# A hybrid mixer and mixture-of-experts block: the serial stretch between the output projection and the first expert, rearranged

### What does this kernel compute?

```python
def moe(h, p):
    ...
    logits = (t @ p['router_w'] + p['router_b']).astype(jnp.float32)
    top_v, top_i = lax.top_k(logits, TOP_K)
    probs = jax.nn.softmax(top_v, axis=-1)
    gates = jnp.einsum('nk,nke->ne', probs, jax.nn.one_hot(top_i, N_EXPERTS, dtype=probs.dtype)).astype(t.dtype)
    y = jnp.zeros_like(t)
    for e in range(N_EXPERTS):
        gu = t @ p['moe_w_gu'][e] + p['moe_b_gu'][e]
        glu, lin = jnp.split(gu, 2, axis=-1)
        glu = jnp.minimum(glu, SWIGLU_LIMIT)
        lin = jnp.clip(lin, -SWIGLU_LIMIT, SWIGLU_LIMIT)
        act = glu * jax.nn.sigmoid(SWIGLU_ALPHA * glu) * (lin + 1.0)
        y = y + gates[:, e:e + 1] * (act @ p['moe_w_down'][e] + p['moe_b_down'][e])
    return y.reshape(shp)
...
h = modulate(rmsnorm(x, norm2_g), shift2, scale2)   # x after the mixer: 256 tokens x 1024, f32
```

### What does the change do?

Five things are done. The squares are made in two halves, each after its half of the residual, and the ones-product of the first half and the products for `m5` stand between the two halves. ScalarE adds the bias of each of the 8 blocks of `h2T` ahead of its copies of `xk` and `fg`, and signals each block. The router keeps its weights stationary, 32 columns wide, and streams 256 tokens, its eight products spread over four groups of output partitions; the partial sums are copied to SBUF and added by two products with repeated identity columns (`rs`). The first `select_pair` stands right behind the positions, ahead of the gates' transposition and the overflow list. The overflow list's own products move behind `select_pair`'s wait and into the first expert, and the gated bias `bdn` moves behind the first `weigh_tokens`.

```diff
-    t += [("w0", 3, 1), ("w1", 0, 1), ("m5", 1, 1), ("fg", 2, 1), ("n2", 3, 1), ("xk0", 0, 1), ("xk1", 1, 1), ("rt", 2, 1),
-          ("hk0", 3, 1), ("hk1", 0, 1), ("pos", 1, 1), ("gt", 0, 1), ("cnd", 1, 1), ("idx", 2, 1), ("lst", 3, 1)]
+    t += [("w0", 3, 1), ("w1", 0, 1), ("m5", 1, 1), ("fg", 2, 1), ("n2", 3, 1), ("xk0", 0, 1), ("xk1", 1, 1), ("rt", 2, 1), ("rs", 3, 1),
+          ("hk0", 0, 1), ("hk1", 1, 1), ("pos", 3, 1), ("gt", 0, 1), ("cnd", 2, 1), ("idx", 3, 1), ("lst", 2, 1)]
...
+        partial = glu[:, 0:L]
-        sq2 = cat.rearrange("p k t -> p (k t)")
+        sq2 = h2k.rearrange("p a b -> p (a b)")
...
-                    sp.wait_ge(h2_ready, 1)
+                    sp.wait_ge(h2_ready, KD)
...
             R.drained("m5", act.copy(m5r[0:E, :], pair("m5")[0:E, :]))
-            R.arrived(act, "fg")
-            R.drained("fg", act.copy(fgr, pair("fg")))
             R.emptied(act, "n2")
             inverse_root(r2, r2).then_inc(root_ready, 1)
+            for k in range(KD):
+                act.wait_ge(h2_scaled, k + 1)
+                act.activation(h2T[:, k, :], h2T[:, k, :], ACT.Identity, bias=mod[:, 24 + k, 0:1]).then_inc(h2_ready, 1)
             R.arrived(act, "xk0")
             R.drained("xk0", act.copy(xk[:, 0, :], pair("xk0")))
             R.arrived(act, "xk1")
             R.drained("xk1", act.copy(xk[:, 1, :], pair("xk1")))
-            for k in range(KD):
-                act.wait_ge(h2_scaled, k + 1)
-                ins = act.activation(h2T[:, k, :], h2T[:, k, :], ACT.Identity, bias=mod[:, 24 + k, 0:1])
-            ins.then_inc(h2_ready, 1)
+            R.arrived(act, "fg")
+            R.drained("fg", act.copy(fgr, pair("fg")))
...
                 R.drained(f"w{i}", ins)
-            settle()
-            R.emptied(dve, "w1")
-            R.emptied(dve, "w0")
-            dve.tensor_tensor(sq2, flat(xT), flat(xT), ALU.mult).then_inc(squares_ready, 1)
+                settle()
+                R.emptied(dve, f"w{i}")
+                half = flat(xT[:, 4 * i:4 * i + 4, :])
+                dve.tensor_tensor(sq2[:, 4 * L * i:4 * L * i + 4 * L], half, half, ALU.mult).then_inc(squares_ready, 1)
...
-            dve.wait_ge(late_in, 48)
-            R.emptied(dve, "m5")
-            dve.tensor_tensor(bdn[0:E, :], bdn[0:E, :], m5r[0:E, :], ALU.mult).then_inc(bias_gated, 1)
             R.arrived(dve, "rt")
-            R.drained("rt", dve.tensor_tensor(lgt, pair("rt", 64).rearrange("p (a b) -> p a b", a=2), rbb.unsqueeze(1).to_broadcast([P, 2, E]), ALU.add))
-            R.emptied(dve, "rt")
+            R.drained("rt", dve.tensor_copy(partial, pair("rt", L)))
+            R.arrived(dve, "rs")
+            R.drained("rs", dve.tensor_tensor(lgt, pair("rs", 64).rearrange("p (a b) -> p a b", a=2), rbb.unsqueeze(1).to_broadcast([P, 2, E]), ALU.add))
+            R.emptied(dve, "rs")
...
             run(dve.tensor_scalar(spos, spos, -1.0, None, ALU.add))
+            slot_ids = C[:, C_IOTA, :][:, 0:SLOTS]
...
+            select_pair(0)
             R.arrived(dve, "gt")
...
-            R.arrived(dve, "lst")
-            step(dve.tensor_copy(ints[:, 0:1], pair("lst", 1)))
-            step(dve.tensor_copy(ints[:, 8:8 + EXTRA], pair("lst", 64)[:, 16:16 + EXTRA]))
-            dve.wait_ge(zeroed, 2)
-            R.drained("lst", dve.tensor_copy(ibase[:, E:E + EXTRA], pair("lst", 64)[:, 32:32 + EXTRA]))
...
-            select_pair(0)
             weigh_tokens(0, pos_of(0))
+            dve.wait_ge(late_in, 48)
+            R.emptied(dve, "m5")
+            dve.tensor_tensor(bdn[0:E, :], bdn[0:E, :], m5r[0:E, :], ALU.mult).then_inc(bias_gated, 1)
             dve.wait_ge(gathered, 2)
             select_pair(2)
+            R.arrived(dve, "lst")
+            step(dve.tensor_copy(ints[:, 0:1], pair("lst", 1)))
...
-            pe.wait_ge(dg_ready, 1)
-            for x, name in enumerate(("m5", "fg")):
+            def spread_columns(x, name):
+
                 R.claim(pe, name)
                 for k in range(KD):
                     ins = mm(pair(name)[:, k * P:k * P + P], Cb(C_ONE), dg[:, 8 * x + k, :])
...
-            pe.wait_ge(squares_ready, 2)
+            def block_squares(i):
+
+                pe.wait_ge(squares_ready, 2 + i)
+                for k in range(4 * i, 4 * i + 4):
+                    ins = mm(pair("n2", L), Cb(C_ONE), sq2[:, L * k:L * k + L], start=k == 0, stop=k == 7)
+                return ins
+
             R.claim(pe, "n2")
-            for k in range(KD):
-                ins = mm(pair("n2", L), Cb(C_ONE), sq2[:, L * k:L * k + L], start=k == 0, stop=k == 7)
-            R.filled("n2", ins)
+            block_squares(0)
+            pe.wait_ge(dg_ready, 1)
+            spread_columns(0, "m5")
+            R.filled("n2", block_squares(1))
...
             by_token("xk", xT)
+            spread_columns(1, "fg")
             R.claim(pe, "rt")
-            pe.wait_ge(h2_ready, 1)
+            for k in range(KD):
+                pe.wait_ge(h2_ready, k + 1)
+                j = k % 4
+                ins = mm(pair("rt")[32 * j:32 * j + 32, 0:L], rtw[:, k, :], h2T[:, k, :], start=k < 4, stop=k >= 4, skip=True)
+            R.filled("rt", ins)
+            R.emptied(pe, "rt")
+            R.claim(pe, "rs")
             for t in range(2):
-                for k in range(KD):
-                    ins = mm(pair("rt")[:, E * t:E * t + E], h2T[:, k, t * P:t * P + P], rtw[:, k, :], start=k == 0, stop=k == 7)
-            R.filled("rt", ins)
+                ins = mm(pair("rs")[:, E * t:E * t + E], partial[:, t * P:t * P + P], C[:, C_IOTA, 96:128])
+            R.filled("rs", ins)
             by_token("hk", h2T)
...
             R.emptied(pe, "gt")
-            for name in ("cnd", "idx", "lst", "fg", "m5"):
-                R.emptied(pe, name)
-            for name in ("hk0", "hk1"):
+            for name in ("pos", "fg", "m5", "hk0", "hk1"):
                 R.emptied(pe, name)
...
                     select_back(n)
+                    if first:
+                        overflow_list()
...
+            overflow_counts()
             pe.wait_ge(sel_ready, 4)
             gather(0, 2)
+            overflow_places()
             gather(1, 3)
```

More of the change, by code:

```diff
@@ L1071, in extra_expert @@
                 copy_actT(n, 1, PS[:, 0, 0:256])
+            act.wait_ge(sw_ready, 1)
             copy_gathered(0, 1, 0, 2)
@@ L1649, in _, with select_pair @@
             run(dve.tensor_scalar(spos, spos, -1.0, None, ALU.add))
+            slot_ids = C[:, C_IOTA, :][:, 0:SLOTS]
+            def select_pair(first):
+                for i in range(2):
+                    for b in range(2):
+                        ins = dve.tensor_scalar(sel[:, i, SLOTS * b:SLOTS * b + SLOTS], slot_ids, spos[:, i, bass.ds(first + b, 1)], None, ALU.is_equal)
+                        ins.then_inc(sel_ready, 1)
+            select_pair(0)
             R.arrived(dve, "gt")
@@ L1743, in extra_expert @@
                 dve.tensor_tensor(ye, PS[:, 3, :], m5h, ALU.mult).then_inc(ye_ready, 1)
-            select_pair(0)
             weigh_tokens(0, pos_of(0))
+            dve.wait_ge(late_in, 48)
+            R.emptied(dve, "m5")
+            dve.tensor_tensor(bdn[0:E, :], bdn[0:E, :], m5r[0:E, :], ALU.mult).then_inc(bias_gated, 1)
             dve.wait_ge(gathered, 2)
             select_pair(2)
+            R.arrived(dve, "lst")
+            step(dve.tensor_copy(ints[:, 0:1], pair("lst", 1)))
+            step(dve.tensor_copy(ints[:, 8:8 + EXTRA], pair("lst", 64)[:, 16:16 + EXTRA]))
+            dve.wait_ge(zeroed, 2)
+            R.drained("lst", dve.tensor_copy(ibase[:, E:E + EXTRA], pair("lst", 64)[:, 32:32 + EXTRA]))
             LAST = E // GROUP - 1
@@ L2481, in weighted_bias @@
                 if t == 0:
+                    R.emptied(pe, "lst")
                     pe.wait_ge(bias_gated, 1)
+                else:
+                    R.emptied(pe, "idx")
                 for half in range(2):
@@ L2606, in extra_expert, with overflow_counts, overflow_places, overflow_list @@
                 down(n, at)
+            def overflow_counts():
+                pe.wait_ge(mask_ready, 2)
+                R.claim(pe, "cnd")
+                for t in range(2):
+                    ins = mm(pair("cnd")[0:96, 0:1], msk3[:, t, :], C[:, C_ONE, 0:1], start=t == 0, stop=t == 1)
+                R.filled("cnd", ins)
+            def overflow_places():
+                R.claim(pe, "idx")
+                R.emptied(pe, "cnd")
+                R.filled("idx", mm(pair("idx")[0:96, 0:1], C[0:96, C_TX, 0:96], cand[0:96, 0:1]))
+            def overflow_list():
+                R.claim(pe, "lst")
+                pe.wait_ge(onehot_ready, 1)
+                mm(pair("lst")[:, 0:1], C[0:96, C_ONE, :], cand[0:96, 0:1])
+                mm(pair("lst")[:, 16:32], C[0:96, C_IOTA, 64:65].to_broadcast([96, P]), onehot[0:96, :])
+                R.filled("lst", mm(pair("lst")[:, 32:48], C[0:96, C_IOTA, 65:66].to_broadcast([96, P]), onehot[0:96, :]))
```

(2 more changed lines are left out.)

### Where does the old version spend its time?

The page is one execution under the profiler, slowest core; times in us unless marked ns, Lnnn a source line. Parts: engine busy times, 40 slices in busy tenths (PEclk is TensorE's granted clock), DMA queues, the critical chain, the costliest instruction groups (busy, mean ns, idle before and its releaser), DMA issues.

```text
span 1427.6 us, 21531 instructions
## 1 busy us (share of the span) xinstructions
PE 1315.5 (92%) x9114; PEld 627.3 (44%) x9114; DVE 391.5 (27%) x951; ACT 233.1 (16%) x432; POOL 52.4 (4%) x81
## 2 busy tenths in 40 slices
PE   5999999878889699999999999999999899999997
PEld 2555566568788633333333333333333333333332
DVE  0214427855544311211121122112111221112112
ACT  2231212442221310110010010011010011000001
POOL 0001100242100000000000000000000000000000
PEclk9999999989999799999999999999999999999999
DMA  9463520100105689999999999999999999999995
GB/s 390 182 246 131 204 99 1 59 2 3 62 4 214 269 366 427 426 426 427 427 427 427 427 429 428 428 427 428 428 428 427 427 428 428 427 427 429 426 427 225
DMA packets 33472, 453.81 MB, mean 318 GB/s; under 512 B 3744, under 2 KB 4000, under 8 KB 4352
## 3 DMA queue, kind: packets, MB, share of 16 engines
q1 hardware_dynamic: 33408, 452.86, 75.8%
HBM read 451.79 MB, written 1.05 MB: 317 GB/s over the span
## 4 chain that ended last, share of the span: by engine, by line
PE 45%; DMA 17%; DVE 3%; issue 1%; ACT 1%; DVEq 0%; SPq 0%
PE PS L1775 44%; DMA arena<-in_moe_w_gu 17%; PE PS L2539 1%; DVE arena L1697 1%; DVE arena L1703 1%; DVE arena L1700 1%; PE PS L2530 1%; ACT arena L1013 0%; DVE arena L1696 0%; DVE arena L1604 0%; ACT arena L1088 0%; DVE arena L1768 0%; ACT L764 0%; DVEq L262 0%; DVE arena L1632 0%
## 5 line engine op out<-in xcount | busy, mean ns | idle before, releaser
L1775 PE MATMUL PS<-arena 128*64 128x512 f32 (+10 forms) x8730 | 1266.8, 421 | 72.4 <-DMA arena<-in_ada_first 17.5
L1775 PEld LDWEIGHTS PS<-arena 128*64 128x64 f32 (+5 forms) x8730 | 585.8, 150 | 700.1 <-issue 605.4
L1696 DVE TENSOR_SCALAR arena<-PS 128x256 f32<-128x256 f32 x64 | 38.5, 602 | 522.2 <-PE PS L1775 522.2
L1039 ACT ACTIVATE arena<-arena 128x256 f32<-128x256 f32 x64 | 26.7, 418 | 491.0 <-DVE arena L1696 491.0
L1723 DVE TENSOR_TENSOR arena<-PS,arena 128x512 f32<-128x512 f32 x32 | 22.1, 692 | 219.3 <-PE PS L1775 219.3
L1049 ACT COPY arena<-PS 128x256 f32<-128x256 f32 x32 | 11.9, 373 | 288.7 <-PE PS L2530 288.7
L2539 PE MATMUL PS<-arena 128*128 128x128 f32 x128 | 26.2, 286 | 29.9 <-DVE arena L1703 29.9
L2539 PEld LDWEIGHTS PS<-arena 128*128 128x128 f32 x128 | 14.5, 141 | 56.1 <-DVE arena L1703 30.8
L1697 DVE TENSOR_SCALAR arena<-PS 128x256 f32<-128x256 f32 x64 | 39.0, 609 | 0.0
L1191 DVE SCALAR_TENSOR_TENSOR arena<-PS,arena 128x255 f32<-128x255 f32 (+5 forms) x68 | 32.7, 481 | 13.4 <-ACT arena L800 11.1
L1700 DVE SCALAR_TENSOR_TENSOR arena<-arena 128x256 f32<-128x256 f32 x64 | 27.3, 426 | 2.8
(11 more groups left out here) (252 smaller groups left out, 428.2 us busy)
## 6 DMA issues: line engine op xcount, KB each, us to landing
arena<-in_moe_w_gu SPq DMA_DIRECT2D x128, 2048.0 KB, 27.8
arena<-in_moe_w_down SPq DMA_DIRECT2D x64, 2048.0 KB, 30.2
arena<-in_ada_rest SPq DMA_DIRECT2D x16, 1024.0 KB, 7.4
arena<-in_w_in SPq DMA_DIRECT2D x5, 2048.0 KB, 8.0
arena<-in_ada_first SPq DMA_DIRECT2D x4, 2048.0 KB, 14.9
arena<-in_w_out SPq DMA_DIRECT2D x4, 1024.0 KB, 6.0
arena<-in_tokens SPq DMA_DIRECT2D x1, 2048.0 KB, 21.5
arena<-in_consts SPq DMA_DIRECT2D x1, 1536.0 KB, 31.2
```

The costliest lines, as they stand in the source:

```text
L1039: act.activation(sgm[:, 256 * half:256 * half + 256], glu[:, 256 * half:256 * half + 256], ACT.Sigmoid, scale=ALPHA).then_inc(sig_ready, 1)
L1696: dve.tensor_scalar(by_rest(glu), of_half(0), LIMIT, None, ALU.min).then_inc(glu_ready, 1)
L1775: ins = pe.matmul(out, lhsT, rhs, start=start, stop=stop, skip_group_check=skip)
```

### How fast was the old version?

| | |
|---|---|
| median of 3 runs | 1428.65 us (1428.38 to 1429.41) |
| profiled execution: own time, span | 1429.39 us, 1427.6 us |
| TensorE matmul busy over the span | 1315.5 us, 92% |
| VectorE, ScalarE busy | 27%, 16% |
| HBM read over the span | 451.79 MB |
| end of the projection's last residual on VectorE (L1596) | 460.02 us |
| end of the root on ScalarE (L764) | 468.84 us |
| first gather's products | 491.72 us to 498.09 us |
| first expert's first products | 498.75 us |
| overflow list's six last products, in the chain of waits | 1.45 us |
| granted TensorE clock, 462 to 467 / 489 to 495 / 502 to 504 us | 1.00 / 0.50 / 1.00 |

### What was expected?

Experts were taken as bound by weight loading, so an earlier first expert moves the end equally. Router 7.5 + selection 3.1 - list 0.7 = 9.9 us, less one for handovers, gave 1420.0 us; range 1416.0 to 1423.8.

### What happened to the run time?

The edit hardly moved the run time (-0.32%).

The changed kernel took 1423.48 us (median of 13 runs, 1420.85 to 1425.52) against 1428.38 us for the kernel before in 13 runs beside it. The ratio is 0.9968, with a 95% interval of 0.9960 to 0.9976. That is 4.6 us faster (3.4 to 5.7), where 8.65 us had been forecast; on the base of the forecast, 1428.65 us, the ratio gives 1424.1 us, just above the range.

What follows compares the result with a forecast made beforehand.

Steps and rivals of the forecast that it cites:

- the experts are bound by weight loading: Experts: DMA is busy throughout at 428 GB/s from 728 to 1008 us; an earlier first expert moves the end equally.
- the root would end 1.0 us earlier: Norm: halved squares and half the ones-product leave the critical path, so the root ends 1.0 us earlier.
- the bias would end 2.35 us earlier: Bias ahead of the router: follows VectorE block by block and ends near 471.5 us instead of 473.85.
- TensorE would wait only about one microsecond: Before the router: TensorE has `fg` to do, waits about one us, keeps full clock; logits at 473.5, not 481.0: 7.5 us.
- the sixteen router instructions run one behind the other: Router: sixteen 256-column instructions at 0.234 us each, nearly in step with the bias, ending near 472.5 us.
- a router at half clock: Case at the router: still at half clock, logits near 477.7 us, gain 5.7 us, time 1423.0 us; no chance given.
- the early selection brings 3.1 us net: Selection before the first expert: 4.0 us, less about 0.9 for counts, transposition and places around the gather.
- the list costs 0.7 us inside the first expert: Overflow list: at most 1.4 us, likely half, returns inside the first expert ahead of the first freed buffer.
- 1.0 for unseen handovers: Whole sum: one us taken off the 9.9 us gain for handovers that could not be seen.
- the gather might run at full clock: Case at the gather, half clock before: at full clock another 2.5 us gained, time 1417 us; no chance given.

### Why the gain was about half of the forecast

**The main cause.** The change made the kernel 4.6 us faster (1423.48 us, ratio 0.9968, 0.9960 to 0.9976). The gain comes from the router, whose products and their sum took 3.8 us instead of 7.3 from first product to logits, and from the selection ahead of the overflow list, 3.2 us between logits and first expert. Forecast were 8.65 us. Most of what is missing was lost in one place that the forecast overlooked: the router's accumulators stand in the same pair of PSUM banks as `fg`, and the change moved ScalarE's copy of `fg` behind the bias and behind both copies of `xk`. TensorE idled 7.1 us until that copy was done. With only the accumulators' pair changed, the logits came 4.4 us and the first expert 3.2 us earlier, the time from the last residual to the end fell by 3.4 us, and the kernel took 1419.73 us (ratio 0.9930, 0.9902 to 0.9957). With the copy of `fg` moved two places forward, the router moved with it by 1.81 us.

The last residual, from which several times below are counted, is the last block that VectorE writes in the mixer. Seven kernels were traced, each once: the one before, the changed one and five variants of it.

**That the experts are bound by weight loading, so that an earlier first expert brings the end forward by the same: right.** From the first expert to the end the seven traces show 928.85 to 929.95 us, while the first expert itself began anywhere from 29.29 to 38.72 us after the last residual, 9.4 us apart. From the first reload to the end they show 924.57 to 925.16 us. DMA moved 428 GB/s from 728 to 1008 us before and after, and 427 from 504 to 1400.

**That the root would end 1.0 us earlier: right, but it didn't reach the end.** The root was done 8.8 us after the last residual before and 7.8 after the change. **That the bias would end 2.35 us earlier: right within 0.3 us,** it was done 11.7 us after the last residual against 13.8, and equally lost. The first router product came 14.45 us after the last residual, later than the 13.96 of before. With the split squares and the moved bias undone and `fg` copied ahead of the root again, the rest of the change kept, the first expert even came 1.0 us earlier.

**That TensorE would wait only about one microsecond after the products of `fg` and then run the router at full clock: this step failed.** The forecast looked at TensorE's own queue and at the bias and did not ask who had to empty the banks. In the trace of the changed kernel TensorE was idle from 465.7 to 472.7 us, the granted clock fell to 0.50 at 470.8, and the router's products ran at that clock. The forecast took 7.5 us off at the logits; 2.97 came. The 7.5 us are nearly what the kernel with the accumulators in the other pair shows: its logits came 7.38 us earlier than those of the kernel before, and from the last residual to the end it took 8.91 us less. There TensorE waited 1.6 us ahead of the router and ran it at a granted clock of 1.00.

**That the sixteen router instructions run one behind the other: wrong too, in the other direction.** They were priced at 0.234 us each at full clock, which is 7.5 us for all at half clock. Spread over four groups of output partitions they took 1.94 us at half clock; on one group seven took 0.43 us each before the clock came back, and all sixteen 5.18 us. The Trainium skill, "TensorE: Matmul & The Clock Gate", part 3 on packing small matmuls, says that products whose outputs lie in different column groups run at the same time, and gives 2.38 times for three groups with 512 columns. The traces here agree that they overlap: sixteen times 0.43, an estimate for one group at half clock throughout, against 1.94 us is a factor of 3.5 on four groups. The trace of the kernel before already had the price, since the mixer has a product of this form: from 46.86 us on, at a granted clock of 1.00, sixteen instructions with 512 columns on four groups took 1.92 us, 0.12 us each.

This overlap is why the wait for `fg` cost no more than it did. The forecast named a gain of 5.7 us for a router at half clock, with the logits 3.3 us earlier; 2.97 and 5.55 us came. That was luck: the router started later than any case of the forecast had it, and its products took 5.5 us less than the 7.5 of that case; the two errors nearly cancelled.

**That the early selection brings 3.1 us net: right.** From the logits to the first expert it was 17.49 us before and 14.26 after, 3.23 less. With this part alone undone the first expert came 3.71 us later. The timed runs put the loss at 1.3 us, with about 2 us either way. **That the list costs 0.7 us inside the first expert, ahead of the first freed buffer: right:** the rest grew from 928.85 to 929.50, and the first reload came 4.79 us behind the first expert's first product instead of 4.21.

**The sum.** 2.97 + 3.23 - 0.65 = 5.55 us by the traces. Forecast were 7.5 + 3.1 - 0.7, less 1.0 for unseen handovers. That makes 8.9; the forecast time of 1420.0 is 8.65 below the base. The timed runs say 3.4 to 5.7.

**The clock behind the router.** That the gather might run at full clock and bring 2.5 us more did not happen: its first part ran at half clock in the changed kernel, until 487.8 us. Where the router finished earlier and at full clock, TensorE idled 2.7 us for the top four, the clock fell again, and 1.2 of 4.4 us were given back before the first expert. What would keep the clock up there was not tried.

### What carries over to other kernels?

Before pricing an operation that is moved forward, list everything that it waits for, the buffer it writes included, and find where the change puts the operation that frees that buffer: here a copy that nobody needed soon held the router, and choosing another pair of banks was worth 3.2 us at the first expert. Look for the price of a new form of instruction in the trace at hand: here the mixer had it. When one resource paces the rest of the kernel (929 us of weight loading here), count from the last common event to its start; that number isolates a change of 5 us from a mixer whose end varied by 4.2 us. Products with 32-column weights may be spread over the output groups when they are independent accumulations.

### What did the runs show of the hardware?

Column groups overlapped for f32 products of 128 x 32 weights and 256 columns: at half clock four instructions started per 0.43 us on four groups, one per 0.43 us on one group. When the router followed the bias block by block on four groups, at full clock, its sixteen instructions took 3.32 us because ScalarE, at 0.41 us for a block, paced them.

The granted clock followed different courses after the same idle time. After 7.06 idle microseconds the changed kernel stayed at 0.50 from 470.8 to 487.8 us, through router, transpositions, positions and the first part of the gather. In the kernel with one column group, with the same 7.05 us of idle time and the same start of the router, the clock had fallen at 467.7, was back at 1.00 at about 474.4 us and stayed there to about 484.7, through 2.6 idle microseconds. So the transpositions took 3.65 us in the one and 1.97 in the other.

That the longer router brought the clock back is not shown. It fits that the other two traces with a late router on four groups, the one with `fg` copied first and the one with the selection undone, have the transpositions at half clock too (3.65 us). Against it stands the kernel before: its clock fell at 473.2 us, TensorE worked from 473.99 without a pause, and the clock stayed at 0.50 until 483.4. How much of what the overlap saves was paid in the clock therefore stays open.
